# Two boundary units kept in idle buffers, slot counts from one-pass operands, gate rows computed in parts

## What was changed

Unit DENSE_AT (22, the first of the dense part) and unit MIX_AT[1] (the first of mixer 1) are split into `tok_hi` and `tok_lo` in place of a slot of `w_hi` and `w_lo`. The split of unit 22 moves ahead of the boundary on ScalarE and VectorE, and the fourth unit of each part is split inside the boundary. In the boundary VectorE multiplies quarter 1 by the post gain before it splits the second unit, ScalarE splits the third unit before it squares quarter 3, and TensorE transposes the quarters 1 and 3 inside a part, earlier than before. The count matmuls read a mask and constants of type float32r (one pass; ScalarE copies the constants at the start of mixer 1). Gate sums, slot one-hots and gate rows are made later and in parts, and TensorE makes the scales after the third unit, not after the first.

```diff
--- before.py
+++ after.py
@@ -107,7 +107,7 @@
         bnag = sb("bnag", [P, NT, 2], F32)
         lg = sb("lg", [P, NT, NE], F32)
         rank = sb("rank", [P, NT, NE], F32)
-        mask = sb("mask", [P, NT, NE], F32)
+        mask = sb("mask", [P, NT, NE], F32R)
         gate = sb("gate", [P, NT, NE], F32)
         pos = sb("pos", [P, NT, NE], F32)
         pos2 = sb("pos2", [P, NT, NE], F32)
@@ -222,6 +222,7 @@
         shifted = sem("shifted")
         exp_ok = sem("exp_ok")
         mask_ok = sem("mask_ok")
+        tri_ok = sem("tri_ok")
         count_ps = sem("count_ps")
         xg_h = sem("xg_h")
         xg_l = sem("xg_l")
@@ -276,8 +277,12 @@
         POS = (0, 2, 1, 3)
         TOKEN_ORDER = (0, 2, 1, 3)
 
+        ASIDE = (DENSE_AT, MIX_AT[1])
+
         def home(like):
 
+            if like in ASIDE:
+                return tok_hi[:, :], tok_lo[:, :]
             if FOUR_AT <= like < END_UNIT:
                 k = (like - FOUR_AT) % (SPLIT + 1)
                 if k == 0:
@@ -287,7 +292,11 @@
 
         def look_back(like):
 
-            return SPLIT + 1 if FOUR_AT <= like < END_UNIT else SPLIT
+            if FOUR_AT <= like < END_UNIT:
+                return SPLIT + 1
+            if like in ASIDE:
+                return 5
+            return 2 * SPLIT if like - SPLIT in ASIDE else SPLIT
 
         def quarter(tensor, q):
             return tensor[:, q % 2, (q // 2) * CW:(q // 2 + 1) * CW]
@@ -454,7 +463,8 @@
                 at = MIX_AT[l]
                 z = Z[l]
                 for c in range(7):
-                    hi(at + 2 * c + 3)
+                    if l == 0 or c:
+                        hi(at + 2 * c + 3)
                     if c == 0:
                         act.wait_ge(rstd_ok, 2 * l + 1)
 
@@ -490,10 +500,13 @@
                         hi(at + 20)
                     evict_hT(3 * l + 1, 4 - z, q, q)
                 hi(at + 21)
+                if l == 0:
+                    hi(at + 22)
                 square_out(2 * l, z, 0)
                 square_out(2 * l, z, 2)
                 root_out(2 * l, 0)
-                hi(at + 22)
+                if l:
+                    hi(at + 22)
 
             def dense():
 
@@ -508,8 +521,9 @@
                         nc.scalar.activation(gT_hi[:, 1 - par, :, :],
                                              bank[2 + 1 - par][:, :].rearrange("p (f s) -> p f s", f=2),
                                              ACT.Copy).then_inc(gT_h, 1)
-                    hi(DENSE_AT + (s + 3), DENSE_AT + sl + 3, turns)
-                    if like == 0:
+                    if like:
+                        hi(DENSE_AT + (s + 3), DENSE_AT + sl + 3, turns)
+                    else:
                         act.wait_ge(rstd_ok, 2)
 
                     act.wait_ge(unit_used, DENSE_AT + (s + 2))
@@ -564,12 +578,12 @@
                     at = act.value_load(starts[0:1, r, 0:1], min_val=0, max_val=SLOTS)
                     for h in range(2):
                         pick(h, at)
-                for i in range(0 if r else 3, 4):
+                for i in range(0 if r else 3, 5):
                     hi(u + i)
                 scales(n, bank[2][:, 0:2])
                 act.wait_ge(grs_ok, n + 1)
                 silu_group(n * GX, u + 1)
-                for i in range(4, 7):
+                for i in range(5, 7):
                     hi(u + i)
                 turned(n * GX)
 
@@ -677,10 +691,11 @@
                 evict_hT(k + 2, 0, 0, 0)
                 if k == 0:
                     hi(first + 1)
+                evict_hT(k + 2, 0, 1, 2)
+                hi(first + 2)
                 square_out(k, base, 3)
                 root_out(k, 1)
-                evict_hT(k + 2, 0, 1, 2)
-                hi(first + 2)
+                hi(first + 3)
                 square_of_x(2 * k + 2, 0)
                 evict_hT(k + 2, 0, 2, 1)
                 evict_hT(k + 2, 0, 3, 3)
@@ -697,6 +712,8 @@
             hi(MIX_AT[1] + 1)
             boundary(1, 4, MIX_AT[1])
             fetch(ACT.Gelu)
+            nc.scalar.activation(S[:, :, :], cst[:, C_TRI:C_TRI + 2 * P].rearrange("p (t s) -> p t s", t=NT), ACT.Copy)\
+                .then_inc(tri_ok, 1)
             mixer(1)
 
             def evict_xT(q):
@@ -844,13 +861,11 @@
             def boundary(k, base, first):
 
                 tile_0(k, base)
-                if k == 0:
-                    lo(first)
                 evict_hT(k + 2, 0, 0, 0)
+                times_post(k, base, 1)
                 lo(first + 1)
                 evict_hT(k + 2, 0, 1, 2)
                 lo(first + 2)
-                times_post(k, base, 1)
                 rms_out(k, 1)
                 new_x(k, 1)
                 new_xn(k, 1)
@@ -859,6 +874,7 @@
                 evict_hT(k + 2, 0, 2, 1)
                 new_xn(k, 3)
                 evict_hT(k + 2, 0, 3, 3)
+                lo(first + 3)
                 rms(2 * k + 2, rstd[:, 0, :])
                 nc.vector.tensor_copy(st[:, 4, :], rstd[:, 0, :]).then_inc(rstd_ok, 1)
 
@@ -879,7 +895,8 @@
                             nc.vector.tensor_copy(seqU[:, g, :].rearrange("p (i m a) -> p a i m", i=2, a=2),
                                                   bank[side + g][:, :].rearrange("p (a i m) -> p a i m", a=2, i=2))\
                                 .then_inc(fa_out, 1)
-                    lo(at + 2 * c + 3)
+                    if l == 0 or c:
+                        lo(at + 2 * c + 3)
                     if c == 1:
                         spatial_weights(l)
                         dve.wait_ge(z_out, 14 * l + 2)
@@ -958,6 +975,8 @@
                 evict_hT(3 * l + 1, side, 2, 2)
                 evict_hT(3 * l + 1, side, 3, 3)
                 lo(at + 21)
+                if l == 0:
+                    lo(at + 22)
 
             def rest(q, par):
                 dve.wait_ge(gT_h, q)
@@ -972,7 +991,8 @@
                         lo(DENSE_AT + (s + 2), DENSE_AT + sl + 2)
                     if like >= 1:
                         rest(g, 1 - par)
-                    lo(DENSE_AT + (s + 3), DENSE_AT + sl + 3)
+                    if like:
+                        lo(DENSE_AT + (s + 3), DENSE_AT + sl + 3)
                     dve.wait_ge(silu_ok, (g + 1) * NT)
                     for t in range(NT):
                         nc.vector.scalar_tensor_tensor(hid[:, par, t, :], bank[up_bank(like, t)][:, GW:2 * GW],
@@ -997,11 +1017,11 @@
                     nc.vector.tensor_scalar(packed[:, k, 0:SLOTS], bank[k % 4][:, :], gch[:, k:k + 1], None, ALU.mult)\
                         .then_inc(packed_d, 1)
                     if k % 4 == 3:
+                        if k == 7:
+                            between()
                         dve.wait_ge(packed_d, k // 2 + 1)
                         dve.wait_ge(packed_a, k // 2 + 1)
                         pick(0, k // 4, 0)
-                    if k == 3:
-                        between()
 
             def pick(n, h, at):
                 dve.wait_ge(pick_h, n * 2 + (h + 1))
@@ -1034,10 +1054,12 @@
                         pick(n, h, at)
                 for i in range(0 if r else 3, 7):
                     lo(u + i)
-                    if i == 3:
+                    if i == 4:
+                        if r == 0:
+                            first_slots()
+                        gated_hid(n * GX, u + 3)
+                    if i == 5:
                         take_scale(n)
-                    if i == 4:
-                        gated_hid(n * GX, u + 3)
                 turned(n * GX)
 
             def out_of(n, h):
@@ -1162,21 +1184,25 @@
                 low_half(1)
                 lo(MOE_AT + 1)
 
-                def gate_rows():
+                def gate_sums():
                     dve.wait_ge(mask_ok, 1)
-                    link(nc.vector.tensor_tensor(pos[:, :, :], counts[:, 0:2, :], mask[:, :, :], ALU.mult))
-                    one_hot(0, 0)
                     dve.wait_ge(exp_ok, 1)
-                    link(nc.vector.tensor_tensor(gate[:, :, :], gate[:, :, :], mask[:, :, :], ALU.mult))
+                    link(nc.vector.tensor_tensor(gate[:, :, :], gate[:, :, :], mask[:, :, :].bitcast(F32), ALU.mult))
                     link(nc.vector.tensor_reduce(rt[:, 2, :], gate[:, :, :], AX, ALU.add))
                     link(nc.vector.reciprocal(rt[:, 3, :], rt[:, 2, :]))
                     link(nc.vector.tensor_tensor(rt[:, 1, :], rt[:, 3, :], rstd[:, 0, :], ALU.mult))
-                    for t in range(NT):
-                        nc.vector.tensor_scalar(gr[:, t, :, 0], gate[:, t, :], rt[:, 1, t:t + 1], None, ALU.mult)\
-                            .then_inc(gr_ok, 1)
-                        nc.vector.tensor_copy(gr[:, t, :, 1], rstd[:, 0, t:t + 1].broadcast_to([P, NE])).then_inc(gr_ok, 1)
-
-                pack(gate_rows)
+
+                pack(gate_sums)
+                lo(MOE_AT + 2)
```

(27 more changed lines are left out.)

## The program it belongs to

```python
for l in range(DEPTH):                                   # DEPTH = 2
    h = rms_norm(x, pre_mix_g[l])
    y = token_mixer(h, ...)       # h @ w_in, 2-D DFT branch, gMLP branch, gates, @ w_out
    x = x + rms_norm(y, post_mix_g[l])
    h = rms_norm(x, pre_ffn_g[l])
    if l % 2 == 0:
        y = swiglu(h, w1, w3, w2)                        # D_FF = 2816
    else:
        logits = h @ router_w + router_b                 # 8 experts, the 2 best of each token
        top_vals, top_idx = lax.top_k(logits, 2)
        top_w = softmax(top_vals)
        y = sum(gate[:, e:e + 1] * swiglu(h, w1[e], w3[e], w2[e]) for e in range(8))   # D_FF = 3584
    x = x + rms_norm(y, post_ffn_g[l])
```

## Where the time went without the edit

| | |
|---|---|
| time, median of 3 | 1475.53 us (1475.31 to 1475.84) |
| the profiled execution | 1474.68 us, span 1472.5 us |
| TensorE busy | 1453.4 us (99%) |
| VectorE busy | 1155.4 us (78%) |
| ScalarE busy | 963.3 us (65%) |
| mean granted TensorE clock | 0.991 |
| TensorE busy, 520 to 1400 us | 880.00 of 880 us |
| granted clock, 480 to 490 us | 0.50 |

### Profiler output for the unedited kernel

The page is one execution under the profiler, slowest core; times in us unless marked ns, Lnnn a source line. Parts: engine busy times, 40 slices in busy tenths (PEclk is TensorE's granted clock), DMA queues, the critical chain, the costliest instruction groups (busy, mean ns, idle before and its releaser), DMA issues.

```text
span 1472.5 us, 18381 instructions
## 1 busy us (share of the span) xinstructions
PE 1453.4 (99%) x6606; PEld 1201.1 (82%) x6606; DVE 1155.4 (78%) x892; ACT 963.3 (65%) x772; POOL 9.0 (1%) x21
## 2 busy tenths in 40 slices
PE   9999999999999999999999999999999999999996
PEld 7888788887888888888888888888888888888885
DVE  5647645557557788988888888898898888889886
ACT  6444543445445577777777777777777777778765
POOL 1000000000000000000000000000000000000000
PEclk9999999999999899999999999999999999999998
DMA  9544555555444399999999999999999999999993
GB/s 370 221 172 150 221 191 180 198 176 197 165 170 173 118 369 372 369 357 372 379 356 369 365 368 371 377 371 356 359 363 368 374 379 352 359 376 353 375 363 120
DMA packets 62796, 441.50 MB, mean 300 GB/s; under 512 B 7120, under 2 KB 7376, under 8 KB 10016
## 3 DMA queue, kind: packets, MB, share of 16 engines
q1 hardware_dynamic: 61200, 435.87, 78.5%
q0 software_dynamic: 1552, 5.03, 1.0%
HBM read 439.83 MB, written 1.05 MB: 299 GB/s over the span
## 4 chain that ended last, share of the span: by engine, by line
PE 95%; DVE 2%; ACT 2%; DMA 1%; issue 0%; SPq 0%; DVEq 0%; ACTq 0%
PE bank L1259 30%; PE bank L1261 30%; PE bank L1260 30%; PE bank L1569 2%; DVE w_lo L755 1%; DMA raw<-units_a 1%; ACT w_hi L397 1%; PE bank L1267 0%; PE bank L1608 0%; PE bank L1610 0%; PE bank L1378 0%; PE bank L1367 0%; PE bank L1469 0%; PE bank L1703 0%; ACT junk L403 0%
## 5 line engine op out<-in xcount | busy, mean ns | idle before, releaser
L755 DVE TENSOR_TENSOR w_lo<-raw,w_hi 128x2048 fp32r<-128x2048 f32 x403 | 917.1, 2288 | 218.2 <-ACT w_hi L397 217.0
L397 ACT ACTIVATE w_hi<-raw 128x2048 fp32r<-128x2048 f32 x403 | 770.2, 1916 | 192.1 <-PE bank L1261 190.7
L1259 PE MATMUL bank<-w_hi,hT_hi 128*128 128x512 f32 x1336 | 529.4, 396 | 4.5 <-DVE hT_lo L805 2.8
L1261 PE MATMUL bank<-w_hi,hT_lo 128*128 128x512 f32 x1336 | 521.4, 390 | 0.0
L1260 PE MATMUL bank<-w_lo,hT_hi 128*128 128x512 f32 x1336 | 520.6, 390 | 0.0
L1259 PEld LDWEIGHTS bank<-w_hi,hT_hi 128*128 128x128 f32 x1336 | 251.1, 188 | 58.0 <-DVE hT_lo L805 4.2
L1261 PEld LDWEIGHTS bank<-w_hi,hT_lo 128*128 128x128 f32 x1336 | 250.9, 188 | 53.5
L1260 PEld LDWEIGHTS bank<-w_lo,hT_hi 128*128 128x128 f32 x1336 | 251.3, 188 | 50.0
L1259 PE MATMUL bank<-w_hi,gT_hi 128*128 128x512 f32 x524 | 205.3, 392 | 0.0
L1261 PE MATMUL bank<-w_hi,gT_lo 128*128 128x512 f32 x524 | 204.2, 390 | 0.0
L1260 PE MATMUL bank<-w_lo,gT_hi 128*128 128x512 f32 x524 | 203.9, 389 | 0.0
(11 more groups left out here) (186 smaller groups left out, 693.3 us busy)
## 6 DMA issues: line engine op xcount, KB each, us to landing
raw<-units_b SPq DMA_DIRECT2D x336, 1024.0 KB, 6.8
raw<-units_a SPq DMA_DIRECT2D x76, 1024.0 KB, 4.8
gain_post<-gains POOLq DMA_DIRECT2D x4, 512.0 KB, 4.2
x_res<-x SPq DMA_DIRECT2D x2, 512.0 KB, 4.2
raw<-units_a SPq DMA_DIRECT2D x4, 256.0 KB, 7.0
gain_pre<-ln_gb POOLq DMA_DIRECT2D x2, 512.0 KB, 9.2
gain_pre<-gains POOLq DMA_DIRECT2D x2, 512.0 KB, 4.5
out<-x_res SPq DMA_DIRECT2D x4, 256.0 KB, 2.7
```

Of the source, the lines that this page charges most:

```text
L397: nc.scalar.activation(home(like)[0], raw[:, like % RAW, :], ACT.Copy).then_inc(hi_ready, 1)
L755: nc.vector.tensor_tensor(low, raw[:, like % RAW, :], high.bitcast(F32), ALU.subtract).then_inc(lo_ready, 1)
L1259: nc.tensor.matmul(dst, xh, wh, start=start, stop=False)
L1261: return nc.tensor.matmul(dst, xl, wh, start=False, stop=stop)
```

## A guess before measuring

The prediction took TensorE, busy 99% of the span, to bound the kernel. Its terms 2.8 + 0.7 + 1.9 summed to 5.4 us; with a little kept back for new waits it forecast 1470.3 us, likely 1468.6 to 1472.3.

## Measured

The kernel now needs 0.6% less time.

The changed kernel takes 1464.99 us (median of 4, 1464.9 to 1466.36) against 1475.42 us (4 executions, 1474.33 to 1475.84): ratio 0.994, 95% interval 0.9927 to 0.9952, so 10.4 us faster. The forecast was 1470.3 us, in a range of 1468.6 to 1472.3. The profiled execution took 1466.36 us.

A forecast was written before the change was run, and what follows sets the result against it.

The forecast's parts named there:

- where the time can come from: Whole kernel: TensorE is busy 99% of the span; only stage-boundary gaps and the half-clock routing stretch can give time back.
- the weight stream: Expert stage: it keeps TensorE fed throughout, so nothing there should take the gain back.
- the dense boundary: Entering the dense part: waits of 1.41 us for quarter 1 and 1.38 us for hid should go, together about 2.8 us.
- the second mixer's boundary: Entering the second mixer: transposing quarter 1 half a part sooner hides about half of a 1.41 us wait, 0.7 us.
- The half of the old wait: Entering the second mixer: the part of the 1.41 us wait that transposing quarter 1 sooner would not hide.
- the work in the routing: Routing: one-pass counts and moved gate rows and scale matmuls give together about 1.9 us, with some low-clock risk.
- one-pass counts: Routing: ten two-pass count matmuls take 2.14 us while VectorE waits; one-pass operands halve that, 1.0 us.
- the second term: Routing: gate rows leave the packed blocks and scale matmuls move later, 0.9 us with a small wait for the third unit.
- the clock: Around the gather: full clock lost some 4 us more and VectorE's queue stalls, about 1477 us; chances same 0.10, slower 0.03.
- both accounts: Nine-matmul pad: start instant of thin matmuls decides, 1471 to 1474 us; or boundary work or chance decides, near 1476 us.

The follow-up runs named there:

- The later comparison: The changed kernel measured again beside the kernel before on one chip: 1466.32 us against 1473.10 us, ratio 0.9962.
- A pad of 1.35 us: Changed kernel with 6 extra two-pass 128 x 128 matmuls on TensorE in the second mixer, ahead of the routing: 1467.07 us.
- a pad of 3.4 us: Changed kernel with 15 extra two-pass 128 x 128 matmuls on TensorE in the second mixer, ahead of the routing: 1470.25 us.

## Afterwards

### Why the prediction was right in direction and too small

**Main cause: the two boundaries, shown.** The change is faster mainly because TensorE no longer waits at the two boundaries between parts: 4.8 us. With only the boundaries changed and the old routing, the kernel took 1467.27 us against 1473.94 us; with only the routing changed it took 1472.08 us. In the traces the way from mixer 0's last transposes over both boundaries to the first logits fell from 345.47 us to 340.68 us between the same instructions, and to 340.67 us with only the boundaries changed. Behind them the granted clock added to it: TensorE ran at half clock in the routing for 13.7 us in the profile before and for 6.8 us in those of the changed kernel and of the boundaries alone. Why is open (below).

**Right: where the time can come from.** The forecast said that TensorE is the bound, that only its gaps and the half-clock routing can give time back, and that the weight stream would take nothing back in the expert stage. From the first expert unit to the last expert's transposes the changed kernel takes 937.69 us, before 938.46 us, and TensorE is busy for all 880 us between 520 and 1400 us in both.

**Right in mechanism, too small: the dense boundary.** 2.8 us were forecast: VectorE's chain 1.4 us shorter since the first unit's split had left it, and the 1.38 us wait for hid gone since the fourth unit's split went ahead. Both happened. From mixer 0's last transposes the low half of quarter 1 was ready after 27.3 us in place of 28.7. The way from there to the hid transposes fell from 39.40 us (127.64 to 167.04) to 36.10 us (128.50 to 164.60), 3.3 us. The term was mis-sized because waits were read as the profile's idle time. A streaming matmul is shown busy for 0.39 us while the next one starts after 0.23 us, so the printed 1.38 us before the hid transposes was 165.27 to 167.04 us less one pitch (the usual distance from start to start), 1.54 us of loss. The printed 1.41 us behind quarter 1's transposes was 154.41 to 156.41 us less the usual 0.36 us from such transposes to the next matmul, 1.64 us. A small wait before the third unit (151.09 to 151.54 us, 0.22 us lost) had not been counted at all. Two small ones came in their place: 0.23 us before quarter 1's transposes and 0.18 us before its first matmul.

**Too small: the second mixer's boundary.** 0.7 us were forecast, half of one wait hidden. The way over both boundaries gained 4.8 us, so this boundary gave 1.5 us. Transposing the quarter half a part sooner left 0.19 us of a wait that had cost 1.65 us from start to start. The fourth unit, whose split now goes ahead of RMSNorm, began without the 0.4 us that it had been late at 357.20 us, which the sum left out. A new wait took 0.57 us back (printed as 0.41 us), for quarter 2's low half. The half of the old wait that the forecast kept did not come back in front of the transposes, because TensorE reached them later by this new wait: VectorE had their input ready at 342.10 us and they began at 342.16 us.

**Near: the work in the routing.** 1.0 us for one-pass counts and 0.9 us for moving gate rows and scales were forecast. Putting the counts back to two passes lengthened the way from the first logits to the gather by 0.9 us (14.08 against 13.20). The stretch behind the first expert unit gained 0.8 us, but 0.4 us of that was there with the old routing too (938.07 us with only the boundaries changed), so the second term measured 0.4 to 0.8 us.

**The step that failed: the clock, put at nothing in the sum.** The forecast took the half-clock stretch as given and named the clock only as a risk of losing more. In the pair of profiles it shrank from 13.7 to 6.8 us. From the first logits to the gather the time fell by 3.4 us, of which the one-pass counts are 0.9; some 0.6 us went back in the gather, which now begins at half clock (8.83 us against 8.19). So about 1.9 us net were clock. The change in the routing did not do it: with only the boundaries changed the stretch was short (6.8 us), with only the routing changed it was long (13.6 us). That the boundaries shorten it by moving the instant at which the thin logit matmuls come was the author's guess, and it is not shown. The kernel before with nine useless matmuls ahead of the routing also had 6.8 us at half clock in its profile and needed 14.08 us from logits to gather instead of 16.63. But its median stayed within the noise of both accounts (1473.93 against 1473.10 us), and the changed kernel with fifteen such matmuls reached the logits at 472.55 us, 0.25 us before the kernel with only the routing changed, and had 6.9 us at half clock where that one had 13.6.

The Trainium skill, "TensorE: Matmul & The Clock Gate", Part 1, says that the window in which the clock's monitor judges activity is free-running and that the same kernel therefore shows a varying number of slow matmuls from run to run. The runs agree at the start-up: in one profile of the changed kernel the four matmuls of the gain row took 3.78 us, in another 1.98 us.

**Also missed: the spread.** The forecast treated 1475.5 us as the kernel's time. Its later 43 executions lay between 1470.5 and 1476.2 us, with medians of 1473.94 and 1473.10, so the first ones were high ones. Of the 10.4 us first measured, 8.35 us stand in the pair of profiles; the other 2.1 us are luck, the distance of the two profiled executions from their medians (0.7 and 1.4 us). The later comparison gave 6.8 us. The work that the change removed is 4.8 + 0.9 + 0.4 to 0.8, about 6.3 us, where 5.4 us were forecast; the lowest times of the two kernels, 1470.5 and 1464.9 us, lie 5.6 us apart.

**Open.** What sets the length of the half-clock stretch was not settled. Each profile holds one execution, but the mean granted clock is on record for all: it was 0.991 or 0.992 in 25 of 43 later executions of the kernel before, in none of the 9 of the changed kernel, and in 2 of 5 with only the boundaries changed. This mean also holds the start-up and the end, so it does not count the long stretches. It does show that low-clock executions are frequent before the change and were not seen behind it, and that the kernel before has high-clock executions too. In all ten profiles the stretch was long where the clock first fell 2.7 to 3.9 us after the first logits and short where it fell 7.5 us or more after them. A pad of 1.35 us on the changed kernel was expected to cost 2.5 us or more and cost 0.8 us in the median (three executions near 1466 us, three from 1468.0 to 1469.4 us), and a pad of 3.4 us cost 3.9 us.

### What to carry to other kernels

Where a matmul engine is 99% busy, read each of its gaps from start to start less the usual pitch, not as printed idle time, and add the small ones: the boundary into the dense part gave 3.3 us where the printed waits summed to 2.8. Splits or copies that stand in another engine's queue ahead of a chain can go into any buffer that is dead at that moment; it is the queue, not the buffer, that pays. A stretch of thin matmuls at half clock is no constant: in these profiles it was 6.8 us or 13.7 us in the very same routing code. So time such a kernel in many executions, and do not credit a change inside that stretch with a clock that a change elsewhere, or chance, has brought.

### What the runs showed that was not expected

- The kernel before with nine extra matmuls ahead of the routing had 6.8 us at half clock in its one profile, without them 13.7 us, and 16 untouched logit matmuls took 1.95 us in place of 3.58. Whether the nine matmuls or chance did that is not shown.
- The half-clock stretch was long (10.3, 13.6, 13.7 us) in just the three profiles in which the clock first fell within 4 us of the first logits.
- A 128 x 128 float32 matmul of the extra kind takes 0.22 us at full clock, not 0.11: 36 of them are 72 rows of the trace and added 8.1 us. The four-transposes group of 0.44 us holds four instructions of one pass each.
- One-pass against two-pass count matmuls with 8 columns: 1.20 us for 5 against 2.17 us for 10 at half clock, with the rest of the kernel the same. The time goes by the pass, about 0.2 us each.
- The executions of the kernel before spread over 5.7 us (1470.5 to 1476.2), those of the changed one over 1.8 us (9 executions, 1464.9 to 1466.73).
